# The sliding attention's mask: a TensorE product or a VectorE addition

## What was changed

In the score step the fifth product (identity with mask) is gone, and the fourth product ends the accumulation. VectorE adds the mask to the scores in the PSUM bank, before its row maximum. The planner's durations for the two steps are changed with it (TensorE 0.85 to 0.55, VectorE 1.4 to 2.1), and so the order that it writes can change on every engine.

```diff
@@ the planner's steps
-            s('PE', 'sc', 0.85, act('qaT', c), act('kaT', c), act('kaT', c - 1), act('qa2', c), was(dve('pv', c - 1, hp)), pe('PT', c, hp - 1) if hp else was(pe('PT', c - 1, 3)), reader=act('P', c, hp))
-            s('DVE', 'sc', 1.4, pe('sc', c, hp), act('qa2', c))
+            s('PE', 'sc', 0.55, act('qaT', c), act('kaT', c), act('kaT', c - 1), act('qa2', c), was(dve('pv', c - 1, hp)), pe('PT', c, hp - 1) if hp else was(pe('PT', c - 1, 3)), reader=act('P', c, hp))
+            s('DVE', 'sc', 2.1, pe('sc', c, hp), act('qa2', c))
@@ TensorE
-                    e.matmul(ps[:, g_ * 256 + 128:g_ * 256 + 256], lq, kaT3[c % 3][pr, :], start=False, stop=False)
-                m = e.matmul(ps[:, :], identb[:, :], swamb[:, 1 if c == 16 else 0, :].unsqueeze(1).to_broadcast([128, 2, 256]), start=False, stop=True)
+                    m = e.matmul(ps[:, g_ * 256 + 128:g_ * 256 + 256], lq, kaT3[c % 3][pr, :], start=False, stop=g_ == 1)
                 m.then_inc(*pe.up('sc', c, hp))
@@ VectorE
+                s3 = ps[:, :].rearrange("p (h n) -> p h n", n=256)
+                tt(s3, s3, swamb[:, 1 if c == 16 else 0, :].unsqueeze(1).to_broadcast([128, 2, 256]), ALU.add).then_inc(*dve.up())
                 own()
                 e.tensor_reduce(mx[:, hs], ps[:, :].rearrange("p (h n) -> p h n", n=256), AX.X, ALU.max).then_inc(*dve.up())
```

## What the kernel has to compute

```python
s = jnp.einsum('bnqkgd,bnskd->bnkgqs', qb, k_band).astype(jnp.float32) * (dh ** -0.5)
mask = ((k_pos <= q_pos) & (k_pos >= q_pos - WINDOW))[None] & ((blk_start[:, None, None] + k_pos[None]) >= 0)
s = jnp.where(mask[None, :, None, None], s, -jnp.inf)
p = sink_softmax(s, sink)
o = jnp.einsum('bnkgqs,bnskd->bnqkgd', p.astype(v.dtype), v_band)
```

## The kernel as it stood

| | before |
|---|---|
| time, median of 3 runs | 2071.26 us |
| the profiled execution's own time | 2069.04 us |
| its span, slowest core (fastest core) | 2067.3 us (2052.0 us) |
| TensorE (PE) busy | 1946.6 us, 94% |
| VectorE (DVE) busy | 1209.6 us, 59% |
| ScalarE (ACT) busy | 1025.2 us, 50% |
| chain that ended last: PE, DMA, DVE, ACT | 78%, 6%, 6%, 5% |

### One profiled run, no edit

The page is one execution under the profiler, slowest core; times in us unless marked ns, Lnnn a source line. Parts: engine busy times, 40 slices in busy tenths (PEclk is TensorE's granted clock), DMA queues, the critical chain, the costliest instruction groups (busy, mean ns, idle before and its releaser), DMA issues.

```text
span 2067.3 us, 43987 instructions; the slowest of 8 cores (2052.0 to 2067.3 us)
## 1 busy us (share of the span) xinstructions
PE 1946.6 (94%) x11961; PEld 1023.3 (49%) x11961; DVE 1209.6 (59%) x2864; ACT 1025.2 (50%) x2072; POOL 141.4 (7%) x271
## 2 busy tenths in 40 slices
PE   3799999999988999979999999989999999989998
PEld 2465555443344444435455555444555554446554
DVE  2333347888956754446766667456767666454444
ACT  5531157333247553347576565466675655445432
POOL 0011100001000001100000000000000000001110
PEclk9899999999989999999999999999999999999999
DMA  8574466346658444465432321462422324546442
GB/s 224 150 158 72 72 179 161 52 96 138 122 149 245 92 73 78 76 167 119 88 68 52 79 56 39 107 171 54 101 55 53 64 50 80 162 85 93 72 72 93
DMA packets 85759, 212.83 MB, mean 103 GB/s; under 512 B 9076, under 2 KB 30872, under 8 KB 84472
## 3 DMA queue, kind: packets, MB, share of 16 engines
q0 software_dynamic: 38448, 103.99, 31.0%
q1 hardware_dynamic: 47080, 106.03, 15.5%
HBM read 275.64 MB, written 40.41 MB: 153 GB/s over the span
## 4 chain that ended last, share of the span: by engine, by line
PE 78%; DMA 6%; DVE 6%; ACT 5%; issue 3%; SPq 0%; DVEq 0%; ACTq 0%; POOLq 0%
PE ps L881 21%; PE ps L860 19%; PE ps L868 18%; PE ps L828 7%; PE ps L1064 3%; DMA sb_xr<-xb 2%; DMA sb_wgu<-wgu 1%; PE ps L834 1%; DMA sb_xr<-xa 1%; DMA sb_xr<-x 1%; PE ps L949 1%; ACT sb_hn L1197 1%; PE ps L901 1%; PE ps L1030 1%; DVE sb_sg L1483 1%
## 5 line engine op out<-in xcount | busy, mean ns | idle before, releaser
L860 PE MATMUL ps<-sb_hT,sb_wgu 128*128 128x512 bf16 (+2 forms) x2464 | 519.6, 355 | 34.6 <-DMA sb_wgu<-wgu 15.1
L868 PE MATMUL ps<-sb_hT,sb_wgu 128*128 128x512 bf16 (+2 forms) x2464 | 517.2, 353 | 3.1 <-ACT sb_hT L1206 2.0
L881 PE MATMUL ps<-sb_wd,sb_actb 128*128 128x512 bf16 (+1 forms) x2200 | 500.7, 381 | 15.1 <-DVE sb_actb L1483 10.2
L860 PEld LDWEIGHTS ps<-sb_hT,sb_wgu 128*128 128x128 bf16 x2464 | 238.0, 99 | 251.5 <-issue 52.1
L1217 ACT ACTIVATE sb_sg<-ps 128x512 f32<-128x512 f32 (+2 forms) x242 | 135.2, 559 | 441.0 <-PE ps L860 342.7
L868 PEld LDWEIGHTS ps<-sb_hT,sb_wgu 128*128 128x128 bf16 x2464 | 239.0, 99 | 211.1 <-issue 9.4
L881 PEld LDWEIGHTS ps<-sb_wd,sb_actb 128*128 128x128 bf16 (+1 forms) x2200 | 208.7, 98 | 266.5 <-issue 35.7
L1527 DVE SCALAR_TENSOR_TENSOR sb_xr<-ps,sb_xr 128x512 f32<-128x512 f32 x384 | 258.3, 688 | 115.8 <-PE ps L881 112.6
L1483 DVE TENSOR_TENSOR sb_actb<-sb_sg,ps 128x512 bf16<-128x512 f32 (+2 forms) x308 | 188.7, 613 | 174.1 <-PE ps L868 136.9
L1483 DVE TENSOR_TENSOR sb_sg<-sb_sg,ps 128x512 f32<-128x512 f32 (+2 forms) x242 | 154.5, 638 | 226.1 <-ACT sb_sg L1221 218.5
L828 PE MATMUL ps<-sb_win,sb_mix 128*128 128x512 bf16 (+1 forms) x904 | 199.4, 367 | 1.9 <-DVE sb_mix L1705 0.8
(11 more groups left out here) (271 smaller groups left out, 1765.3 us busy)
## 6 DMA issues: line engine op xcount, KB each, us to landing
sb_wgu<-wgu POOLq DMA_DIRECT2D x132, 512.0 KB, 6.0
sb_wd<-wd POOLq DMA_DIRECT2D x132, 256.0 KB, 5.7
x<-sb_xr SPq DMA_DIRECT2D x32, 512.0 KB, 3.5
sb_xm<-x SPq DMA_DIRECT2D x32, 512.0 KB, 5.6
sb_mix<-win SPq DMA_DIRECT2D x8, 1426.0 KB, 11.5
sb_xr<-xa SPq DMA_DIRECT2D x16, 512.0 KB, 15.5
sb_xr<-xb SPq DMA_DIRECT2D x16, 512.0 KB, 10.6
x<-sb_xm SPq DMA_DIRECT2D x16, 512.0 KB, 2.9
```

The source lines that it names most:

```text
L860: m = e.matmul(ps[:, 0:w], wgu[:, n % RING, 0, dc, :], hTv[:, dc, t0:t0 + w], start=dc == 0, stop=dc == 7)
L868: m = e.matmul(ps[:, 0:w], wgu[:, n % RING, 1, dc, :], hTv[:, dc, t0:t0 + w], start=dc == 0, stop=dc == 7)
L881: m = e.matmul(ps[0:nt, :], actv[:, jl, i * 128:i * 128 + nt], wdv[:, jl, half * 512:(half + 1) * 512], start=jl == 0, stop=jl == nj - 1)
```

## Measured

New time over old: 0.9936, so faster.

| | before | after |
|---|---|---|
| time, median | 2071.44 us (4 runs) | 2057.55 us (4 runs) |
| ratio, 95% interval | | 0.9936 (0.9921 to 0.995) |
| span, slowest core (fastest core) | 2067.3 us (2052.0 us) | 2055.8 us (2025.5 us) |
| TensorE busy | 1946.6 us, 94% | 1934.6 us, 94% |
| VectorE busy | 1209.6 us, 59% | 1248.8 us, 61% |

One run of each kernel was disturbed (2192.74 and 2129.36 us), and the ratio leaves it out, as the medians from here on leave out such runs. The kernel is faster by 0.64%, 13.9 us by the medians; 2061 us was predicted.

The account below looks back on a forecast made before the run. The prediction took TensorE to bound the kernel in the stretch with the 64 score blocks (busy 765.7 of 791 us). It summed 2071.3 - 14.1 + 4 = 2061 us, with 2050 to 2077 us to hold it 8 times in 10.

Parts of the forecast that it names:

- the products: Score steps: 64 mask products leave TensorE at 0.22 us each, 14.1 us, nearly all of it leaving the end.
- the additions: Score steps: 64 mask additions on VectorE at 0.8 us, 51 us, mostly hidden behind TensorE; 4 us of new waits allowed.
- the order: On every engine: new durations make the planner write another order, moving some microseconds either way; no term in the sum.
- The way to the other side: TensorE, waiting on VectorE for banks and gate products, waits for half the added 51 us: 2083 us; no separate chance given.

## Afterwards

### Why the prediction was right in its number and wrong in its reasons

The kernel went from 2071.4 to 2057.6 us, and 2061 us had been predicted, with a range of 2050 to 2077 us. The main cause of the gain is the new order of the work, which the planner writes from the changed durations ("new order" below, with the PSUM banks that the plan deals out; "old order" is the plan from 0.85 and 1.4): with only the planner's two assumed durations changed, and the mask still a product on TensorE, the kernel took 2053.8 us, 18.5 us less than the 2072.3 us of before timed beside it. The move of the mask, taken alone in the old order, made it 31.0 us slower (2103.3 us). That the number came out right is luck. The sum was -14.1 for the products, +4 for the additions and nothing for the order, -10.1 us in all. Measured one after the other, the order gave -18.5, taking the products out -12.7 and putting the additions in +16.4 us, -14.8 in all (-13.9 for the whole change, timed by itself). An order worth 19 us, left out of the sum, met additions that cost 12 us more than it had allowed. Taken the other way round, the move of the mask gave +31.0 us and the order then -45.8.

- **The 64 products take 14.1 us of TensorE, and nearly all of it leaves the end.** The size of the work was right: TensorE's matmuls, by the distances between their starts, came to 15.1 us less. Leaving the end is a step that failed. With the mask left out altogether in the old order, the kernel took 2068.3 us against 2072.3 us: 4.0 of 14.1 us were gained. TensorE's waits grew from 74.0 to 83.7 us as its work shrank; what it waited for came no sooner. In the new order the products were worth 12.7 us (2053.8 against 2041.1).
- **The additions take 51 us of VectorE and mostly hide, with 4 us of new waits.** The price of one was right (0.69 us, and 0.79 us to the next operation). The busy time of VectorE rose by 39 us (1209.6 to 1248.8), not 51: the wait of 0.1 us behind each is not busy time. The 4 us were mis-sized: the additions cost 35.0 us in the old order (2068.3 to 2103.3) and 16.4 us in the new (2041.1 to 2057.5). The estimate came from the two longest waits of TensorE in the list of the trace, read as few microseconds; they come to 9.8 us (7.1 and 2.7), and TensorE's idle time in that stretch to 25.3 us (791.0 less 765.7). The list also leaves out what a matmul's own record covers: counted by the distances between starts there were 74 us of waits from the first row maximum to the end. And VectorE's busy share of 66% in the stretch of the score steps was a mean. At the place that was looked at, between down projections, VectorE's only gaps were waits for its own last result: one attention step followed another after 5.56 us, and with the addition, in the old order, after 6.16 us, while TensorE stood still for 0.61 us for a bank that VectorE had yet to free.
- **The planner's order can move some microseconds either way.** Its direction was left open, and it was entered into the sum with nothing. Taken first, it was the largest term: 18.5 us. VectorE's planned duration carries it for the larger part: 2.1 us alone gave 2051.8 us, 1.4 us (before) 2071 to 2073 us, and 0.7 us 2095.5 us. The four operations of that step take 1.5 us (1444.94 to 1446.44 in the trace of before, 0.69 + 0.16 + 0.43 and the gaps between). TensorE's number alone (0.85 to 0.55, and the step takes 0.55 us in the trace of before, mask product and all) also gave 8.6 us, and 1.5 in place of 1.4 on VectorE gave 8.4 us, so part of the 18.5 us may be the luck of one plan. With both numbers changed TensorE's waits fell from 74.0 to 54.4 us, 8 of them ahead of feed-forward products and 3 ahead of the transposes of the attention weights. With 2.1 those transposes stand later in TensorE's order (6.9 us of other work between them and the scores, against 6.2) and the score steps farther apart. Which of this makes the order better is not shown.
- **The way to the other side.** Half of the added 51 us exposed, 2083 us, was named as the strongest rival, and the range of 2050 to 2077 us left it out. With the old order kept this came true, and more: 2103.3 us, with 35.0 of the 51 us exposed.

What could have warned ahead: the change touches numbers that write the order of all engines, so its effect has three parts and not two. And in the trace of before the score step takes 0.55 us where the plan had 0.85, so the plan was known to be off. How much the order would give could only be measured: the planner's own simulation ends 12.9 us earlier with both numbers changed, but 3.2 us later with VectorE's 2.1 alone, which ran 19 us faster.

"Trainium Kernel Development and Optimization" of the Trainium skill, in its section on performance expectations, says that the busy time of matmuls is a poor measure of how near a kernel is to its limit, since matmuls are pipelined. The traces agree: TensorE was busy for 95, 94, 94 and 92% of the span in kernels of 2054, 2058, 2071 and 2103 us. "PSUM — Partial Sum Buffer" of the Trainium skill says in the section on engine and sequencer instructions that VectorE's and ScalarE's queues are strictly first in, first out, and that matmuls start in program order. What the planner's order and banks alone did here, 18.5 us with the same 11961 matmuls and 2864 VectorE operations, is in line with it.

### What to carry to other kernels

Where a planner or a list fixes the order of the engines, a change of an assumed duration is a change of the whole order: price it by itself, with the code left alone, before giving its gain to the instruction that was moved. Time several plans, too: here they lay between 2052 and 2095 us with the same instructions, and the planner's own end time did not rank them. An engine that is busy for 66% on average can be full in the places where others wait for it: look at the distance between two like steps on it, and at what fills that distance. A TensorE that shows 94% busy can hold waits of up to 7% (74 of 1105 us here, by one way of counting), and they are found in the distances between the starts of its matmuls.

### What had not been expected of the hardware

Little, as the operations took what they had been reckoned at. The mask product, which reads its 512 columns as 256 columns twice, stood 0.227 us ahead of the next matmul, a plain one of 512 columns 0.216 us (median distances in the trace of before). Another product there reads 128 columns four times for its 512 and stood 0.226 us ahead. The wait for its own last result cost VectorE 0.10 to 0.11 us each time (0.69 us of row maximum, 0.80 us to the next start). A run's fastest core can be far from its slowest, with the same instructions on both: 2025.5 against 2055.8 us in the profiled execution of the kernel after. Of the 30.3 us, 18.7 were there before the first row maximum (it began at 936.5 and at 955.2 us), and 9.9 came up to the last (771.1 and 781.0 us later). So a difference of a few microseconds between stretches has to be read from several cores.
